# A hybrid attention and pooling block on eight cores: projections of 1024 tokens per weight tile, and a longer weave of the second output projection

## What was changed

- The first 1024 tokens: K and Q pairs of chunks 0 and 1 come first, each pair of weight tiles used for both chunks in turn or nearly so, before any V or U tile; chunk 1 has rotary tables of its own, and the eight pairs use four staging tiles hst in turn. All eight PSUM banks serve these tiles until the V tiles of chunk 0 are done.
- The first loads are reordered: weights of K and Q and both chunks of x first, then V, U and pooling weights; the one-hot, triangle and identity loads are issued after the eight pairs.
- U tiles of chunk 0 alternate with V tiles of chunk 1; U tiles of chunk 1 move among the K and Q pairs of chunk 2; later tiles are ordered anew. The 32 maxima of the block selection are issued in two deferred groups.
- The prices of the attention chunks and of oproj(1) are changed.
- The three gate/up weight loads for the second half's first tiles are issued after the late down-projection weights, and p8 of the first half starts with the first 11 of 22 contraction steps of three token tiles.

```diff
-    ropeC = T("ropeC", [128, 512], F32, 172 * KB)
-    ropeS = T("ropeS", [128, 512], F32, 174 * KB)
+    ropeC = [T(f"ropeC{i}", [128, 512], F32, (172 + 4 * i) * KB) for i in range(2)]
+    ropeS = [T(f"ropeS{i}", [128, 512], F32, (174 + 4 * i) * KB) for i in range(2)]
+    hst = [T(f"hst{i}", [128, 2, 512], BF16, (124 + 2 * i) * KB) for i in range(4)]
     kst = T("kst", [128, 2, 512], BF16, 176 * KB)
     qst = [T(f"qst{g}", [128, 2, 512], BF16, (178 + 2 * g) * KB) for g in range(2)]
...
-    GEN = [ps[5], ps[6], ps[7]]
+    GEN = [ps[i] for i in (5, 6, 7, 0, 1, 2, 3, 4)]
...
     def rope_load(c, after=()):
-        ld(ropeC[:], ropeC_d[:, c * 512:(c + 1) * 512], after)
-        ld(ropeS[:], ropeS_d[:, c * 512:(c + 1) * 512], after)
+        i = 1 if c == 1 else 0
+        ld(ropeC[i][:], ropeC_d[:, c * 512:(c + 1) * 512], after)
+        ld(ropeS[i][:], ropeS_d[:, c * 512:(c + 1) * 512], after)
 
 
     ld_cast(wqk[0][:], wqk_d[0])
     for i in range(4):
         ld_cast(xc[0][:, 2 * i:2 * i + 2, :], xT_d[0][:, 2 * i:2 * i + 2, :])
     ld_cast(wqk[1][:], wqk_d[1])
-    first = [xc[0][:, 2:4, :]]
-    rope_load(0, first)
-    ld(small[:], small_d, first)
+    rope_load(0, [xc[0][:, 6:8, :]])
+    ld(small[:], small_d)
+    ld_cast(wqk[2][:], wqk_d[2], [xc[0][:, 4:6, :]])
+    ld_cast(wqk[3][:], wqk_d[3])
+    ld_cast(xc[1][:], xT_d[1])
+    for i in range(4, 8):
+        ld_cast(wqk[i][:], wqk_d[i])
+    rope_load(1, [wqk[3][:]])
+    ld(AM[:], am_d)
+    ld_cast(wv[:], wv_d)
     for i in range(4):
-        ld_cast(wu[:, i, :, :], wu_d[i], [xc[0][:, 4:6, :]] if i == 0 else ())
-        if i < 3:
-            ld_cast(wqk[2 * i + 2][:], wqk_d[2 * i + 2])
-            ld_cast(wqk[2 * i + 3][:], wqk_d[2 * i + 3])
-        if i == 0:
-            ld_cast(wpool[:], wpool_d)
-    ld_cast(wv[:], wv_d)
+        ld_cast(wu[:, i, :, :], wu_d[i])
+    ld_cast(wpool[:], wpool_d)
     memset("dve", uh[:], 0.0)
     memset("pool", mhalf[:], -0.5)
...
     def late_loads():
-        ld_cast(xc[1][:], xT_d[1])
-        yield
         for h in range(H):
             ld_cast(kh[64:72, h, :], oh_d)
         ld_cast(tri[:], tri_d)
...
     def rope_pair(c, w, st, tq):
+        rC, rS = ropeC[1 if c == 1 else 0], ropeS[1 if c == 1 else 0]
         for hf in range(2):
             b = nbank()
             for dt in range(8):
@@ -546,17 +549,23 @@
                 if dt % 4 == 3:
                     yield 4
             if hf == 0:
-                tt("dve", tq[0][:], b[:, :], ropeC[:], ALU.mult)
-                tt("dve", tq[1][:], b[:, :], ropeS[:], ALU.mult)
+                tt("dve", tq[0][:], b[:, :], rC[:], ALU.mult)
+                tt("dve", tq[1][:], b[:, :], rS[:], ALU.mult)
             else:
-                tt("dve", tq[2][:], b[:, :], ropeS[:], ALU.mult)
+                tt("dve", tq[2][:], b[:, :], rS[:], ALU.mult)
                 tt("pool", st[:, 0, :], tq[0][:], tq[2][:], ALU.subtract)
-                tt("dve", tq[3][:], b[:, :], ropeC[:], ALU.mult)
+                tt("dve", tq[3][:], b[:, :], rC[:], ALU.mult)
                 tt("pool", st[:, 1, :], tq[1][:], tq[3][:], ALU.add)
             tile_end()
...
+    hs_n = [0]
+
     def kq_pair(c, g, kind):
-        st = kst if kind == 0 else qst[g]
+        if c < 2:
+            st = hst[hs_n[0] % 4]
+            hs_n[0] += 1
+        else:
+            st = kst if kind == 0 else qst[g]
         yield from rope_pair(c, 4 * g + 2 * kind, st, tqs[1 if c == 3 and kind == 1 else 0])
...
         if kind == 0:
-            defer(2, lambda: kmeans(c, g))
+            defer(2, lambda: kmeans(c, g, st))
             defer(4, lambda: kmeans_bd(c, g))
...
-    def kmeans(c, g):
+    def kmeans(c, g, st):
         km = kms[g]
         for i in range(4):
-            src = kst[:, i // 2, (i % 2) * 256:(i % 2) * 256 + 256]
+            src = st[:, i // 2, (i % 2) * 256:(i % 2) * 256 + 256]
...
-        for r in range(4):
+        defer(1, lambda: gate_max((0, 1)))
+        defer(2, lambda: gate_max((2, 3)))
+        defer(3, gate_sel)
+
+    def gate_max(rs_):
+        for r in rs_:
             for h in range(H):
                 S.op("dve", (lambda r, h: lambda e: e.max(out=srt[:, r, h * 8:(h + 1) * 8], in_=gm[:, r, h * 8:(h + 1) * 8]))(r, h),
                      reads=[gm[:, r, h * 8:(h + 1) * 8]], writes=[srt[:, r, h * 8:(h + 1) * 8]])
+
+    def gate_sel():
         thr = bcast(srt[:, 0, 3:4], [[8, 32], [0, 8]])
         gv = gm[:].rearrange("p r (h n) -> p (r h) n", n=8)
         S.op("dve", lambda e: e.tensor_tensor(out=gv, in0=gv, in1=thr, op=ALU.is_lt), reads=[gm[:], srt[:]], writes=[gm[:]])
...
-        def U(g):
+        def U(c, g):
             yield from u_tile(c, g)
-            defer(1, (lambda c, g: lambda: pool_sub(c, g))(c, g))
-            defer(3, (lambda c, g: lambda: pool_mm(c, g))(c, g))
+            defer(1, lambda: pool_sub(c, g))
+            defer(3, lambda: pool_mm(c, g))
 
         def rows(c):
             gate_rows(c)
             done.add(("R", c))
 
-        c = 0
-        yield from K(0)
-        ts("dve", hb[:], bgate, 0.5, None, ALU.mult)
-        ts("dve", ps0[:], pscale[:, 0:1], 0.5, None, ALU.mult)
-        yield from U(0)
-        yield from Q(0)
+
+        for i, (c, g, kind) in enumerate(((0, 0, 0), (0, 0, 1), (1, 0, 0), (1, 0, 1),
+                                          (0, 1, 0), (1, 1, 0), (0, 1, 1), (1, 1, 1))):
+            yield from kq_pair(c, g, kind)
+            if i == 0:
+                ts("dve", hb[:], bgate, 0.5, None, ALU.mult)
+                ts("dve", ps0[:], pscale[:, 0:1], 0.5, None, ALU.mult)
         next(late)
-        yield from K(1)
-        yield from U(1)
+        rope_load(2)
+        for r in range(4):
+            yield from v_tile(0, r)
+        GEN[:] = ps[5:]
         next(late)
-        yield from Q(1)
-        rope_load(1)
-        ld(AM[:], am_d)
-        yield from U(2)
-        next(late)
-        yield from U(3)
-        for r in range(4):
-            yield from V(r)
         done.add(("R", 0))
-        c = 1
-        yield from K(0)
-        yield from U(0)
+        for g in range(4):
+            yield from U(0, g)
+            yield from v_tile(1, g)
         next(late, None)
-        yield from Q(0)
-        yield from K(1)
-        yield from U(1)
-        yield from Q(1)
-        rope_load(2)
-        yield from U(2)
-        yield from U(3)
-        for r in range(4):
-            yield from V(r)
         done.add(("R", 1))
+
         c = 2
-        yield from K(0)
-        yield from U(0)
-        yield from V(0)
-        yield from U(1)
-        yield from V(1)
-        yield from K(1)
-        yield from U(2)
-        yield from V(2)
-        yield from U(3)
-        yield from V(3)
+        yield from kq_pair(c, 0, 0)
+        yield from U(1, 0)
         while ("A", 0) not in done:
             yield None
-        yield from Q(0)
-        yield from Q(1)
+        yield from kq_pair(c, 0, 1)
+        yield from U(1, 1)
+        yield from kq_pair(c, 1, 0)
+        yield from U(1, 2)
+        yield from kq_pair(c, 1, 1)
         rope_load(3)
+        yield from U(1, 3)
+        defer(2, lambda: gate_scores(2))
+        yield from v_tile(c, 0)
+        for g in range(3):
+            yield from U(c, g)
+            yield from v_tile(c, g + 1)
+        yield from U(c, 3)
         c = 3
-        yield from U(0)
-        yield from V(0)
-        gate_scores(2)
-        yield 4
-        yield from K(0)
-        yield from U(1)
-        yield from V(1)
-        yield from K(1)
+        yield from v_tile(c, 0)
+        yield from U(c, 0)
+        yield from kq_pair(c, 0, 0)
+        yield from U(c, 1)
+        yield from v_tile(c, 1)
+        yield from kq_pair(c, 1, 0)
         rows(2)
         yield 2
-        yield from U(2)
-        yield from V(2)
-        yield from U(3)
-        yield from V(3)
+        yield from U(c, 2)
+        yield from v_tile(c, 2)
+        yield from U(c, 3)
+        yield from v_tile(c, 3)
         mg_load()
         mg_load()
         while ("A", 1) not in done:
             yield None
-        yield from Q(0)
-        yield from Q(1)
+        yield from kq_pair(c, 0, 1)
+        yield from kq_pair(c, 1, 1)
         defer(2, lambda: (gate_scores(3), mg_load()))
-        defer(7, lambda: rows(3))
+        defer(9, lambda: rows(3))
         yield from merge(0)
...
-            p7_load()
+            if half == 1 or f < NF - 3:
+                p7_load()
             if half == 0 and f < 11:
                 ld_cast(wd[f][:], wd_d[:, f, :])
             if half == 0 and not O1.live:
...
     def p8(half):
+        banks = {}
+
+        def dmm(tl, bk, hv, f):
+            mm(bk[:, :], hT[:, f, tl * 128:(tl + 1) * 128], wd[f][:, hv * 512:(hv + 1) * 512], f == 0, f == NF - 1)
+
         for tl in range(8):
             t_ = half * 8 + tl
-            ts_ = slice(tl * 128, (tl + 1) * 128)
             rw = row[t_ % 4]
             st = stt_[:, t_ % 4, :]
```

(27 more changed lines are left out.)

## What the kernel has to compute

```python
z = x @ w_in                        # q, k, v (512 each) | pool (512) | two gates (1024 each)
q, k = rope(heads(q)), rope(heads(k))               # 8 heads of 64
gate = q . mean(k per block of 256), past blocks only
sel = top_k(gate, 3)                # own block (causal) and up to 3 past blocks
y_attn = softmax(q k^T / 8 over own and selected blocks) @ v
y_pool = per group: (trailing mean over 2, 4, 8, 16 tokens - u) @ w_pool * pool_scale
mix = (sigmoid(g_a) * (y_attn @ w_branch_attn) + sigmoid(g_p) * (y_pool @ w_branch_pool)) @ w_out
x1 = layer_norm(alpha * x + mix)
a = causal depthwise conv of width 3 over (x1 @ w_ffn_gate)   # 2816 wide
out = layer_norm(alpha * x1 + (gelu(a) * (x1 @ w_ffn_up)) @ w_ffn_down)
```

## Where the time went without the edit

| | before |
|---|---|
| median of 3 runs | 1003.22 us (1002.61 to 1155.88) |
| profiled execution's own time | 1002.68 us |
| its span, slowest core | 1001.1 us (all cores 996.1 to 1001.1) |
| TensorE matmuls busy | 934.3 us, 93% |
| VectorE / ScalarE / GpSimd busy | 579.6 / 455.5 / 262.7 us |
| chain that ended last | TensorE 76%, VectorE 8%, issue 6%, GpSimd, DMA and ScalarE 3% each |

### One profiled run, no edit

The page is one execution under the profiler, slowest core; times in us unless marked ns, Lnnn a source line. Parts: engine busy times, 40 slices in busy tenths (PEclk is TensorE's granted clock), DMA queues, the critical chain, the costliest instruction groups (busy, mean ns, idle before and its releaser), DMA issues.

```text
span 1001.1 us, 17139 instructions; the slowest of 8 cores (996.1 to 1001.1 us)
## 1 busy us (share of the span) xinstructions
PE 934.3 (93%) x4895; PEld 474.0 (47%) x4992; DVE 579.6 (58%) x1066; ACT 455.5 (45%) x832; POOL 262.7 (26%) x303
## 2 busy tenths in 40 slices
PE   4787988989999999999999898999999999999996
PEld 1333554556666664444444443444444444444442
DVE  5346756663433333465467877665666665664766
ACT  0434564757777773244545456553002555544000
POOL 4745243531131223355413422210000000000000
PEclk9989999999999999999999999999999999999999
DMA  8963001062242229954356654895322654440221
GB/s 124 187 115 86 12 11 48 22 116 33 35 82 36 53 33 176 200 149 107 107 102 161 151 114 95 203 175 97 105 85 82 151 84 69 80 83 3 91 99 63
DMA packets 42461, 95.77 MB, mean 96 GB/s; under 512 B 6592, under 2 KB 15296, under 8 KB 41728
## 3 DMA queue, kind: packets, MB, share of 16 engines
q0 software_dynamic: 22432, 52.37, 32.6%
q1 hardware_dynamic: 19936, 42.29, 12.8%
HBM read 125.89 MB, written 16.78 MB: 143 GB/s over the span
## 4 chain that ended last, share of the span: by engine, by line
PE 76%; DVE 8%; issue 6%; POOL 3%; DMA 3%; ACT 3%; SPq 1%; DVEq 0%; ACTq 0%; POOLq 0%
PE ps L419 75%; DVE cbuf L452 2%; POOL P L439 2%; DVE hT L439 2%; ACT cbuf L436 2%; DMA xT<-xT 1%; DMA wqk<-wqk 1%; DMA k<-kst 1%; PE ps L423 1%; DVE row L452 1%; SPq L416 1%; DVE srt L603 0%; DVE t L439 0%; DVE PT L821 0%; POOL qst L439 0%
## 5 line engine op out<-in xcount | busy, mean ns | idle before, releaser
L419 PE MATMUL ps<-x1T,wgu 128*128 128x512 bf16 x1379 | 309.2, 379 | 12.1 <-DVE hT L439 7.0
L419 PEld LDWEIGHTS ps<-x1T,wgu 128*128 128x128 bf16 x1408 | 137.0, 98 | 177.7 <-issue 14.3
L452 DVE SCALAR_TENSOR_TENSOR cbuf<-abuf,small,cbuf 128x512 f32<-128x512 f32 x176 | 143.9, 818 | 107.0 <-ACT cbuf L436 96.6
L436 ACT ACTIVATE PT<-ps 128x512 bf16<-128x512 f32 (+1 forms) x288 | 153.1, 574 | 102.1 <-PE ps L419 94.8
L419 PE MATMUL ps<-wd,hT 128*128 128x512 bf16 x690 | 151.5, 379 | 0.7
L419 PE MATMUL ps<-PT,Vp 128*128 128x256 bf16 (+1 forms) x584 | 107.7, 268 | 12.6 <-DVE PT L821 10.1
L419 PE MATMUL ps<-q,k 72*128 72x256 bf16 x576 | 108.6, 270 | 0.1
L419 PEld LDWEIGHTS ps<-wd,hT 128*128 128x128 bf16 x704 | 68.9, 98 | 83.0
L436 ACT ACTIVATE abuf<-ps 128x512 f32<-128x512 f32 x88 | 52.3, 594 | 110.6 <-PE ps L419 110.6
L410 POOL DMA_DIRECT2D wgu<-wgu x44 | 23.9, 544 | 292.8 <-PE ps L419 290.4
L419 PE MATMUL ps<-xT,wqk 128*128 128x512 bf16 x251 | 67.5, 401 | 16.4 <-DMA xT<-xT 13.3
(11 more groups left out here) (100 smaller groups left out, 1052.8 us busy)
## 6 DMA issues: line engine op xcount, KB each, us to landing
wgu<-wgu POOLq DMA_DIRECT2D x44, 512.0 KB, 5.3
xres<-x SPq DMA_DIRECT2D x16, 512.0 KB, 5.0
x1s<-row SPq DMA_DIRECT2D x16, 512.0 KB, 2.8
row<-x1s SPq DMA_DIRECT2D x16, 512.0 KB, 8.3
out<-row SPq DMA_DIRECT2D x32, 256.0 KB, 2.0
wd<-wd POOLq DMA_DIRECT2D x22, 256.0 KB, 8.4
wga<-wg POOLq DMA_DIRECT2D x16, 256.0 KB, 4.7
wgp<-wg POOLq DMA_DIRECT2D x16, 256.0 KB, 5.5
```

Of the source, the lines that this page charges most:

```text
L419: S.op("pe", lambda e: e.matmul(out, lhsT, rhs, start=start, stop=stop), reads=[lhsT, rhs], writes=[out])
L436: S.op("act", lambda e: e.activation(out=out, in_=in_, func=func, **kw), reads=rd, writes=[out])
L452: S.op(eng, lambda e: e.scalar_tensor_tensor(out=out, in0=in0, scalar=scalar, in1=in1, op0=op0, op1=op1), reads=rd, writes=[out])
```

## Measured

New time over old: 0.9831, so faster.

| | before | after |
|---|---|---|
| median | 1002.61 us | 985.98 us |
| ratio to the kernel before | | 0.9831, 95% interval 0.9812 to 0.9851 |
| span of the profiled execution, slowest core | 1001.1 us | 984.5 us |
| first attention matmul (median of the 8 cores) | 61.8 us | 68.2 us |
| from there to the first gate/up matmul | 428.9 us | 412.0 us |

The change is worth 1.7%, 17 us. The last three lines of the table were read from each core's timeline. They split the gain by stage: attention starts 6.4 us later, the stretch up to gate/up is 16.9 us shorter, the gate/up stage 7.4 us shorter, and behind it nothing is gained (312.2 us before, 312.6 us after).

What follows compares the result with a forecast made beforehand. TensorE was taken to bound the kernel nearly everywhere, with matmul count unchanged, so only its waits could go. Start 3, woven stretch 9 and second output projection 7 sum to 19 us off 1003: 984 us, range 968 to 1000 us.

Steps and rivals of the forecast that it cites:

- Where TensorE can still win: Projections with the first attention chunks, and second output projection inside gate/up; 25.2 us of large TensorE waits left to win.
- The start: Before attention: fewer weights must land early, pooling tiles lose most of their 5.8 us on PLt; credited with 3 us only.
- late one-hot loads and a rotary chain: At the start: one-hot loads, 3.98 us of issue, follow eight rotary pairs (GpSimd 2.49 us each); attention waits until near 65 us.
- The woven stretch: Behind the start: maxima issued in halves and evenly woven chunks cut PT waits (10.1 us); with what is left of PLt, 9 us.
- The second output projection: Inside gate/up: at the higher price its work thins out over the whole stage; 7 us from hT waits and idle time.
- The down-projection's new order gives nothing.: In the down-projection: its new order was credited with no gain.
- The strongest way to the other side: Around 50 to 75 us: TensorE idle and low-clocked for about 15 us, start loses what the rest wins; time stays 1002 us.

## Afterwards

### Why the prediction was right, and where a term was off

984 us was forecast and 985.98 us measured. The forecast gave nearly equal chances to a gain over 2% (0.48) and one within 2% (0.47); it came at 1.7%. The cause of the gain is that TensorE, with the same matmuls, waits less and runs less often at the low clock: between the first attention matmul and gate/up its waits fell from 16.9 to 9.6 us and its time at 1.2 GHz from 15.4 to 5.7 us (medians of the cores), and in gate/up the waits fell as told below. Three parts that hardly touch each other gave about 5 to 6 us each: the split of the block selection (alone 0.9946 of the time before), the thinner second output projection together with its later weight loads and the new start of the down-projection (alone 0.9937), and the new order of loads and tiles with its attention prices (alone 0.9947), each known to about 0.2%. They add to 1.70%, and the whole change gives 1.69%.

That the sum came so near is luck in part: the start was put 3 us too high, the stretch behind it 2 us too low.

- **Where TensorE can still win.** The prediction took TensorE as the bound and its waits as all that could go. The bound held; the clock came on top of the waits. With no matmul taken out, the stretch from the first attention matmul to gate/up fell from 428.9 to 412.0 us and gate/up itself from 195.6 to 188.2 us.

- **The start, forecast to win 3 us.** It won nothing. When attention starts, the kernel after has done 28 matmuls of 512 columns more (164 against 136); at 0.215 us each (four in 0.86 us, from start to next start) that is 6.0 us of work. Attention starts 6.4 us later, so the start lost 0.4 us, which is less than the scatter of the starts. The 5.8 us of waits on the pooling tiles (PLt) went as forecast, but waits for the second chunk of x (7.8 us), for the copy of a V tile (4.5 us) and for the one-hot rows (2.4 us) came instead. The reason that the prediction gave for its low figure, late one-hot loads and a rotary chain in GpSimd and VectorE, was found; the step it missed is what delays that chain. Issued beside more of the first loads, the first sine table took 15.2 to 17.3 us to land on the eight cores, where it had taken 5.6 to 6.6 us, and most of the eight pairs then followed one another every 4.0 us, VectorE and GpSimd in turn. With only the tables loaded earlier that table lands in 5.4 to 8.2 us and the kernel takes 979.77 us, 5 us less. The Trainium skill, "DMA: Bandwidth & Descriptors", section "Issuing engines are not separate DMA queues", says that transfers started by different engines run on the same 16 transfer engines and interleave; the two landing times agree with it, for a table issued on its own queue beside weights on GpSimd's. The one-hot loads cost a wait of 1.6 to 2.5 us on each core. With them alone issued earlier it is gone and attention follows the V copy 2.7 us sooner; two executions took 983.7 and 981.5 us, too few to settle what that is worth in time.

- **The woven stretch, forecast to win 9 us.** It won 16.9 us, less the 6.0 us of work that had moved ahead of it: 10.9 us. The mechanism named, VectorE held up by 32 maxima in a row, is shown: with only that run split the stretch falls by 5.9 us. The size was reckoned from waits alone, 10.1 us of them on the attention weights (PT), and of these only 4.6 us went; other waits and the clock made up for it. Behind a wait of 2.1 us four matmuls took 1.91 us instead of 1.02, at 1.2 instead of 2.4 GHz, and the half rate held from 222.8 to 226.2 us, so that this wait cost about 3.8 us by my estimate: 2.1 of waiting and half of 3.4. The Trainium skill, "TensorE: Matmul & The Clock Gate", Part 1, says that the low clock is the default and activity releases it; the rows agree so far that the clock fell behind a wait and came back under matmuls. The other half comes from the new order: alone it shortens the stretch by 11.9 us, 5.9 us of it beyond the moved work. In its trace the wait behind the first selection is gone, and so are 2.2 of the 2.4 us that TensorE had waited in this stretch for the key means of the selection (kmbd); which of its edits does it stays open. That weight tiles serve two chunks was not run by itself.

- **The second output projection, forecast to win 7 us.** The stage won 7.4 us; the waits on the products of gate and up (hT) fell from 7.0 to 2.1 us and those on the gate tiles before the convolution (abuf) from 3.6 to 1.6 us. This was right.

- **"The down-projection's new order gives nothing."** Read as a gain of its own the rows bear it out: behind the first down-projection matmul the kernel takes 312.6 us, before 312.2 us. As a reason to leave it out of the sum it was wrong. With the higher price alone the kernel took 1012.46 us, 1.06% longer than before: the late down-projection weights were issued behind gate/up loads that wait for TensorE, nine of eleven after the down-projection had begun, and TensorE waited 14.2 us for them. Together, the later gate/up loads and the new order of the contraction steps give the 7.4 us a place to stay.

- **The strongest way to the other side**, a start that gives back the rest, came in part: from 50 to 75 us TensorE is less busy (18.1 against 20.9 us of 25), at a lower granted clock (0.80 against 0.86). Beside the moved work it cost only the 0.4 us above, so it ate the 3 us of the start and not the rest; early tables show that some 5 us lay there.

### What to carry to other kernels

When an in-order engine serves a bottleneck engine as well as a side job, cut the side job's long run of small operations into pieces; look at what the bottleneck waits for right behind such a run, and at the rate of its first matmuls after the wait. A stage that is thinned out ends later in the program, and loads placed behind it are issued later, behind others that wait: change the price and the order of these loads together. When a chain of products and sums is put first, the small tables it reads must be issued ahead of the bulk loads, not behind them.

### What the runs showed of the hardware

- A run of 32 maxima of 8 elements kept VectorE busy for 2.27 us, and the comparison that read them began 1.4 us (first selection) and 1.8 us (second) after their end; the profile names nothing that it waited for.
- Behind a wait of 2.1 us TensorE ran at half its rate for 3.4 us: four matmuls took 1.91 us that take 1.02 us elsewhere. All eight cores had such a stretch at both selections, and none with the maxima split.
- On the cores read a sine table of 256 KB landed 6.2 us (before) or 6.6 us (tables early) after its issue, and 16.7 us in the kernel after, where it was issued at 15.4 us beside the second chunk of x and more weights.
- In GpSimd's order a load that waits holds those behind it: with the higher price alone nine weight loads were issued at 680.55 us, behind one that had waited 5.3 us for TensorE.
